# Attention 1: one product with the values for each head in 256 columns, in place of one for each query tile in 128

**Profile.** The page is one execution under the profiler, slowest core; times in us unless marked ns, Lnnn a source line. Parts: engine busy times, 40 slices in busy tenths (PEclk is TensorE's granted clock), DMA queues, the critical chain, the costliest instruction groups (busy, mean ns, idle before and its releaser), DMA issues. The chain is left out here.

```text
span 1214.7 us, 26014 instructions
## 1 busy us (share of the span) xinstructions
PE 1185.8 (98%) x9722; PEld 1144.9 (94%) x9722; DVE 826.6 (68%) x1287; ACT 697.9 (57%) x1135; POOL 105.3 (9%) x120
## 2 busy tenths in 40 slices
PE   9999999999999999999999899999999799999998
PEld 8998999999997789999999899999999678999998
DVE  7767866665668877666668996665567556766543
ACT  6635665544445556666557966654456566666432
POOL 1000200000100220000121010000112122000000
PEclk9999999999999999999999999999999899999999
DMA  7522555556663235666664455666675323666663
GB/s 276 168 96 88 173 177 180 179 174 199 190 206 122 87 105 185 193 191 191 209 213 153 160 186 178 191 204 188 193 243 166 113 74 109 195 194 191 206 194 106
DMA packets 57578, 207.85 MB, mean 171 GB/s; under 512 B 6352, under 2 KB 7568, under 8 KB 57248
## 3 DMA queue, kind: packets, MB, share of 16 engines
q1 hardware_dynamic: 57136, 203.52, 53.4%
q0 software_dynamic: 288, 3.21, 0.7%
q10 hardware_dynamic: 80, 0.07, 0.0%
HBM read 205.66 MB, written 1.05 MB: 170 GB/s over the span
## 5 line engine op out<-in xcount | busy, mean ns | idle before, releaser
L1578 DVE TENSOR_TENSOR w_lo<-w_raw,w_hi 128x1024 fp32r<-128x1024 f32 x379 | 466.2, 1232 | 90.7 <-ACT w_hi L521 88.5
L521 ACT CAST w_hi<-w_raw 128x1024 fp32r<-128x1024 f32 x379 | 394.9, 1045 | 177.8 <-PE acc L1003 172.5
L1001 PE MATMUL acc<-x_hi,w_hi 128*128 128x256 f32 (+1 forms) x1720 | 489.3, 284 | 6.2 <-DVEq L1966 2.3
L1002 PE MATMUL acc<-x_lo,w_hi 128*128 128x256 f32 (+1 forms) x1720 | 483.4, 281 | 0.0
L1003 PE MATMUL acc<-x_hi,w_lo 128*128 128x256 f32 (+1 forms) x1720 | 483.1, 281 | 0.0
L1001 PEld LDWEIGHTS acc<-x_hi,w_hi 128*128 128x128 f32 x1720 | 324.2, 188 | 11.8 <-issue 5.3
L1002 PEld LDWEIGHTS acc<-x_lo,w_hi 128*128 128x128 f32 x1720 | 324.1, 188 | 0.4
L1003 PEld LDWEIGHTS acc<-x_hi,w_lo 128*128 128x128 f32 x1720 | 324.1, 188 | 0.0
L1003 PE MATMUL acc<-m_hi,w_lo 128*128 128x256 f32 x512 | 141.5, 276 | 0.0
L1001 PE MATMUL acc<-m_hi,w_hi 128*128 128x256 f32 x512 | 141.5, 276 | 0.0
L1002 PE MATMUL acc<-m_lo,w_hi 128*128 128x256 f32 x512 | 141.5, 276 | 0.0
(11 more groups left out here) (337 smaller groups left out, 1668.2 us busy)
## 6 DMA issues: line engine op xcount, KB each, us to landing
w_raw<-weights SPq DMA_DIRECT2D x381, 512.0 KB, 4.1
bias<-bias_rows POOLq DMA_DIRECT2D x1, 2048.0 KB, 10.3
h<-hT SPq DMA_DIRECT2D x4, 272.0 KB, 4.5
bias<-bias_rows POOLq DMA_DIRECT2D x1, 1088.0 KB, 6.2
outT<-h SPq DMA_DIRECT2D x4, 256.0 KB, 4.5
con<-constants SPq DMA_DIRECT2D x1, 913.0 KB, 8.8
w_raw<-weights SPq DMA_DIRECT2D x2, 256.0 KB, 3.3
par<-cols SPq DMA_DIRECT2D x1, 84.0 KB, 1.9
```

Of the source, the lines that this page charges most:

```text
L521: nc.scalar.copy(w_hi[:, slot, :], w_raw[:, slot, :]).then_inc(hi_ready, 1)
L1001: nc.tensor.matmul(out, wh, xh[:, k, tok], start=first and n == 0, stop=False)
L1002: nc.tensor.matmul(out, wh, xl[:, k, tok], start=False, stop=False)
L1578: V.tensor_tensor(w_lo[:, slot, :], w_raw[:, slot, :], w_hi[:, slot, :].bitcast(F32), ALU.subtract)\
```

**Timings so far.**

| what | value |
|---|---|
| median of 3 runs | 1217.19 us (1215.86 to 1218.16) |
| the profiled execution's own time | 1216.56 us |
| its span in the profile | 1214.7 us |
| PE busy | 1185.8 us (98%) |
| DVE busy | 826.6 us (68%) |
| ACT busy | 697.9 us (57%) |
| stretch 408 to 434 us (attention 1): PE, DVE, ACT busy | 24.13, 19.61, 18.26 us of 26.00 |

**Computes.**

```python
def dsa_mixer(h, w_in, g_kv, w_uk, w_uv, w_out, rel_bias):
    ...
        admissible = key_chunk[None, :] <= q_chunk[:, None]
        score = jnp.where(admissible[None], score, -jnp.inf)
        top_val, top_idx = lax.top_k(score, n_sel)
    ...
        logits = jnp.where(valid[:, None], logits, -jnp.inf)
        p = jax.nn.softmax(logits, axis=-1).astype(c.dtype)
        u = jnp.einsum('bhqk,bqkc->bqhc', p, c_sel)
        return jnp.einsum('bqhc,hcd->bqhd', u, w_uv)
    ...
    return o @ w_out
```

**Modification.** The product with the values is done once for each head, after both of its query tiles have been turned, over 256 columns and all three key blocks. The buffer of turned probabilities becomes [128, 2 heads, 3 key blocks, 256 queries]; the places of the first tile's queries in blocks 1 and 2 are cleared once, ahead of the attention, by two VectorE memsets, and ScalarE's copies write around them.

```diff
-        pt1 = get("pt1", [P, 2, 3 * P])
+        pt1 = get("pt1", [P, 2, 3, SEQ])
...
                     act.wait_ge(s_("ptr1"), k + 1)
-                    if k >= 2:
-                        act.wait_ge(s_("pv1"), k - 1)
-                    nc.scalar.copy(pt1[:, k % 2, 0:m], trans1[k % 2][:, 0:m])
-                    nc.scalar.copy(pt1[0:n - m, k % 2, m:m + P], trans1[k % 2][0:n - m, m:m + P])\
+                    if k < 2:
+                        act.wait_ge(s_("pt1_cleared"), 2)
+                    elif hd >= 2 and k % 2 == 0:
+                        act.wait_ge(s_("pv1"), hd - 1)
+                    nc.scalar.copy(pt1[:, hd % 2, 0:blocks, queries],
+                                   trans1[k % 2][:, 0:blocks * P].rearrange("p (b q) -> p b q", b=blocks))
+                    nc.scalar.copy(pt1[0:META, hd % 2, blocks, queries], trans1[k % 2][0:META, blocks * P:blocks * P + P])\
                         .then_inc(s_("pt1_ready"), 1)
...
-            def values1(t):
-                hd, qt = t // 2, t % 2
-                pe.wait_ge(s_("pt1_ready"), t + 1)
-                if t == 0:
+            def values1(hd):
+
+                pe.wait_ge(s_("pt1_ready"), 2 * hd + 2)
+                if hd == 0:
                     pe.wait_ge(acc_free, MT["dsa_q2nd"] + 4)
-                if hd >= 4 and qt == 0:
+                if hd >= 4:
                     pe.wait_ge(s_("at_ready"), hd - 3)
-                blocks = key_blocks(t)
-                for b, (b0, m) in enumerate(blocks):
-                    ins = nc.tensor.matmul(acc[hd % 4][:, qt * P:(qt + 1) * P], vh[0:m, b, hd * P:(hd + 1) * P],
-                                           pt1[0:m, qt, b0:b0 + P], start=(b == 0), stop=(b == len(blocks) - 1))
+                for b, rows in enumerate((P, P, META)):
+                    ins = nc.tensor.matmul(acc[hd % 4][:, 0:SEQ], vh[0:rows, b, hd * P:(hd + 1) * P],
+                                           pt1[0:rows, hd % 2, b, :], start=(b == 0), stop=(b == 2))
                 ins.then_inc(s_("pv1"), 1)
...
-                if t >= 2:
-                    values1(t - 2)
+                if t >= 3 and t % 2:
+                    values1((t - 3) // 2)
...
+            for par_ in range(2):
+                V.memset(pt1[:, par_, 1:3, 0:P], 0.0).then_inc(s_("pt1_cleared"), 1)
             take_top(1, [0, 1])
```

More of the change, by code:

```diff
@@ L729, in _ @@
                     k = t - 2
-                    n = T if k % 2 else T - P
-                    m = n // P * P
+                    hd, blocks = k // 2, k % 2 + 1
+                    queries = slice(k % 2 * P, (k % 2 + 1) * P)
                     act.wait_ge(s_("ptr1"), k + 1)
-                    if k >= 2:
-                        act.wait_ge(s_("pv1"), k - 1)
-                    nc.scalar.copy(pt1[:, k % 2, 0:m], trans1[k % 2][:, 0:m])
-                    nc.scalar.copy(pt1[0:n - m, k % 2, m:m + P], trans1[k % 2][0:n - m, m:m + P])\
+                    if k < 2:
[5 more added lines that the diff above has]
+                    nc.scalar.copy(pt1[0:META, hd % 2, blocks, queries], trans1[k % 2][0:META, blocks * P:blocks * P + P])\
                         .then_inc(s_("pt1_ready"), 1)
@@ L748, in _ @@
                     hd = t // 2 - 2
-                    act.wait_ge(s_("pv1"), 2 * hd + 2)
+                    act.wait_ge(s_("pv1"), hd + 1)
                     nc.scalar.copy(at_hi[:, hd, :], acc[hd % 4][:, 0:SEQ]).then_inc(s_("at_hi_ready"), 1)
```

**Forecast.** The prediction took a TensorE-VectorE loop of 3.43 us per head in attention 1 as the bound. Six times 0.49 us (2.9 us), with 0.1 to 0.3 us for memsets, made about 3 us more: 1220.1 us, range 1217.2 to 1222.4.

**Effect.** About level: a run takes 0.34% more time than it did.

The kernel with the change takes 1220.47 us (median of 10 runs, 1218.71 to 1223.67), the kernel before 1216.76 us (median of 10, 1214.39 to 1218.16). The ratio is 1.0034, with a 95% interval of 1.0024 to 1.0043: slower by 3.7 us between the medians. The profiled executions have spans of 1219.3 and 1214.7 us. TensorE is busy for less time than before, 1183.6 us in place of 1185.8.

A forecast was written before the change was run, and what follows sets the result against it.

The forecast's parts named there:

- the loop sets the time: Attention 1: a TensorE-VectorE loop of 3.43 us for each head sets the time, not TensorE's total work.
- the four passes that the change takes away: Attention 1, first tile's product: some 0.8 us removed behind the scores, where VectorE has other work, so no gain.
- The size of a pass: Product in the loop: 0.24 us for each 256-column pass, six make 1.44 us, 0.49 us more for each head.
- The count of heads: Attention 1: five rounds and the last head pay 0.49 us each, 2.9 us; weight splits fill some other rounds.
- The memsets: VectorE's clearing ahead of the attention: may add 0.1 to 0.3 us if its top-k bounds what follows.
- The other side: Attention 1: TensorE's total binds, ten passes (1.75 us) become six (1.44), saving 2.5 us, 1214.7 us; chance of faster 0.10.

**Why the prediction was right, and which terms were too small.**

Main cause. The change makes the kernel slower by 3.7 us (1220.47 to 1216.76) because the product with the values stands in a loop between TensorE and VectorE, and the change made it longer there: TensorE turns (transposes) the first tile's probabilities, does the product, and only then the second tile's scores, for which VectorE waits; VectorE's results in turn release the next turn. The product's share of that loop grew from 0.95 to 1.59 us, and an undisturbed round from 3.43 to 4.05 us. In the traces of the two kernels these rounds make 2.91 us of the 4.18 us that attention 1 takes longer; the other 1.27 us lie in the last two heads, where no later scores are left. With the scores issued ahead of the product, and nothing else altered in the changed kernel, VectorE's wait for them went from 1.40 us to nothing, the round to 3.05 us, and the time to 1217.08 us, level with the kernel before (ratio 1.0004, 0.9995 to 1.0013). It is level because the rounds then became shorter than before the change, 22.55 us from the first to the last scores in place of 25.41 (28.32 with the change), while the last two heads kept their cost: 8.71 us, where it was 6.36 us before the change and 7.63 us with it.

The mechanism. The prediction said that the loop sets the time, and that the four passes that the change takes away lie behind the scores, where VectorE has other work. Both held: TensorE does six passes for a head in place of ten and waits for VectorE instead, 5.8 us at the turns of the first tiles where it was 0.6. With the same scores-first order in the kernel before, the round fell from 3.43 to 3.09 us, which shows the loop there too; its time, 1215.58 us, is not clear of no change. Ten passes of 128 columns without any zeroed place, put where the wide product is, made the round 4.25 us, so the zeros are not the cost. With two of the six passes narrowed again, the round shortened by as much as the product, 0.2 us, and the attention by 1.64 us, about eight times as much.

The size of a pass. I took 0.24 us for a pass of 256 columns, a choice between 0.15 for 128 columns and 0.29 for 272, and so 0.49 us more for a head. The passes start 0.253 us apart on average and the product holds the scores up for 1.59 us rather than 1.44: 0.62 to 0.64 us more for a head. The 0.29 was itself misread: it took off the mean length of the two records of the scores, 0.438 us, where the second lasts 0.39, and in the trace the two start 0.33 us apart. A straight line from 0.15 to 0.33 would have put 256 columns at an estimated 0.31 us, further off than 0.24, so that the choice came so near is partly luck. By its two widths the kernel shows that an f32 pass costs 0.104 us for 128 more columns (0.253 less 0.149). The single starts say the same: 0.22 against 0.11 us between passes over a block of 128 keys, and 0.32 against 0.21 us between the two over the 16 keys, which are thus the slower ones. The Trainium skill, page "TensorE: Matmul & The Clock Gate", section "Back-to-back issue gap", has an isolated gap that grows by one cycle of 2.4 GHz for each column, an estimate of 0.053 us for 128 columns; the f32 passes of this trace grow by about twice that, and the measurement decides.

The count of heads. I counted five rounds and the last head as paying, and left two heads out for VectorE's weight splits. All eight pay: 0.51 us at the first, some 0.62 us in each of three rounds, 0.29 and 0.24 us in the two rounds that a split had lengthened before, and 1.27 us for the last two together, 4.18 us between the traces. The splits did not spare those two heads: with the wide product these five rounds all take about 4.05 us, with a split or without one. This count, with the pass, is why only 2.9 us was forecast for the loop. The forecast time came nearer than its terms: 1220.1 us is 2.9 us above the 1217.19 us of three runs from which it was counted, and the measured 1220.47 us is 3.7 us above the 1216.76 us of ten. Why the medians differ by 3.7 us and the two traces by 4.18 us in this stretch, no run shows; single runs of one kernel lie several us apart.

The memsets. I allowed 0.1 to 0.3 us for clearing the unused places of the buffer, a figure that no row gave. VectorE spends 0.55 us on them, and TensorE's first scores come no later for it: they are 0.55 us behind those of the kernel before, as everything was 0.56 us behind ahead of the change. The term is zero here.

The other side. The prediction's way to a faster time was that TensorE's total of passes binds. It does not in the order that the change keeps. The Trainium skill, page "Perfetto Trace Analysis", section "Matmuls", says that larger matmuls are more efficient than smaller ones where they are possible. The passes agree: six wide ones take 1.59 us where the ten narrow ones at the same place take 1.79 us. The kernel was slower all the same, since the six had replaced only the six in the loop, not the ten.

What stays open. How much the scores-first order gains over the kernel before is not settled by the times, 1215.58 against 1216.55 us. In the traces the stretch from the scores of the first head's second tile to the output projection is 29.91 us in that order with narrow passes, 31.26 us with wide ones, and 31.77 us before. So in the same order the wide product still costs 1.35 us: the rounds give back 0.40 us (22.55 in place of 22.95 us from the first to the last of these scores) and the last two heads take 1.75 us more (8.71 in place of 6.96). How much of this is the longer product, and how much the wait for both tiles' copies, of which the last product shows 0.61 us, no run separates.

**What to carry to other kernels.**

Price a change by what stands between two engines' hand-overs, not by an engine's total: on an engine that works in order, merging two products into one at the later place takes work from a stretch with slack and puts it in front of what the other engine waits for. Where two engines both show waits for each other in every round, look for an instruction that is ready early but queued behind long work, here the next scores, and issue it first. A merged product also ends later for the last round, where nothing hides it: 1.27 us for the last two heads here, and issuing the scores first does not take that part away.

**What was not expected of the hardware.**

TensorE's granted clock fell to 0.50, the lower of its two levels (1.2 in place of 2.4 GHz), at the end of the attention in the profiled executions of all four experiments, and stayed at 1.00 there in those of the kernel before and of the changed kernel. With the scores ahead of the wide product it was 0.50 from 433 to 436 us, after idle times of TensorE of 0.39, 0.61 and 0.92 us. There the output projection's groups of three matmuls came 0.64 us apart (433.39 to 434.03), in place of 0.35 us at full clock (439.52 to 439.87 after the change). With the scores ahead of the narrow products the mean was 0.76 from 430 to 433 and 0.68 from 433 to 436 us, and with the last block's passes narrow it was 0.50 from 436 to 439 us. With ten narrow passes at the place of the wide product it was 0.50 from 436 to 442 us. There TensorE had been idle for 0.89 and 0.88 us at the two turns before (429.51 and 433.50), and its idle times of 0.61 and 0.92 us came after the fall. The changed kernel's profiled execution has idle times of 0.89, 0.61 and 0.92 us at the same places and kept its clock. So such waits stood ahead of each fall or at it, but they do not decide it alone, and what does was not tried.

The clock also goes with the scatter of the times. Of the 27 runs of the kernel before, the eight with a mean granted clock of 0.993 took 1214.28 to 1216.18 us, and the two with 0.989 took 1219.83 and 1220.75 us. A difference of 1 us between two kernels is therefore better read from a stretch of their traces at full clock than from their times.
